# Head transposes with a zero second low half, and the compressed scores taken one unit later

## The edit

In `heads_stage` ScalarE writes both copies of a key's high half in one operation with a broadcast source, and VectorE writes only the first copy of its low half. The second low half is a zero, which GpSimd writes once to each of the two key buffers of the ring; TensorE's first transpose waits for that. In `nsa_stage` `front` moves one unit later, and stands behind `output` and `gated` and ahead of `bias_min`; the step `gated` moves ahead of `bias_min` as well.

```diff
@@ -713,7 +713,16 @@
     def wait_bank_taken(eng, b):
         eng.wait_ge(dve_ev if b % 2 else act_ev, ev_before[b % 2][b // 2 + 1])
 
+    assert len(items) == len(ring)
+    key_slots = [n for n in range(len(items)) if items[n].key]
+    z_ready = sem(name + "_z")
     with nc.Block() as block:
+        @block.gpsimd
+        def _(pool):
+            for i, n in enumerate(key_slots):
+                nc.gpsimd.memset(f32(stage(n)[:, :, 1, 1, :]), 0.0).then_inc(z_ready, 1)
+                pool.wait_ge(z_ready, i + 1)
+
         @block.scalar
         def _(act):
             def evacuate(s):
@@ -729,28 +738,25 @@
                 if s >= 3:
                     act.wait_ge(tr_ready, bank_end[s - 3])
                 src = it.raw(t).rearrange("p (m d) -> p m d", m=it.nm)
-                for dup in range(2 if it.key else 1):
-                    nc.scalar.activation(stage(s)[:, :, 0, dup, :], src, ACT.Copy).then_inc(hi_ready, 1)
+                if it.key:
+                    src = src.unsqueeze(2).to_broadcast([P, it.nm, 2, HD])
+                    nc.scalar.activation(stage(s)[:, :, 0, :, :], src, ACT.Copy).then_inc(hi_ready, 1)
+                else:
+                    nc.scalar.activation(stage(s)[:, :, 0, 0, :], src, ACT.Copy).then_inc(hi_ready, 1)
                 if s >= 2:
                     evacuate(s - 2)
             evacuate(len(seq) - 2)
             evacuate(len(seq) - 1)
-
-        hi_count = []
-        for s, (t, n) in enumerate(seq):
-            hi_count.append((hi_count[-1] if s else 0) + (2 if items[n].key else 1))
-        st_count = hi_count
 
         @block.vector
         def _(dve):
             def lo(s):
                 t, n = seq[s]
                 it = items[n]
-                dve.wait_ge(hi_ready, hi_count[s])
+                dve.wait_ge(hi_ready, s + 1)
                 src = it.raw(t).rearrange("p (m d) -> p m d", m=it.nm)
-                for dup in range(2 if it.key else 1):
-                    nc.vector.tensor_tensor(stage(s)[:, :, 1, dup, :], src,
-                                            f32(stage(s)[:, :, 0, dup, :]), ALU.subtract).then_inc(st_ready, 1)
+                nc.vector.tensor_tensor(stage(s)[:, :, 1, 0, :], src,
+                                        f32(stage(s)[:, :, 0, 0, :]), ALU.subtract).then_inc(st_ready, 1)
 
             def evacuate(s):
                 for b in range(bank_end[s - 1] if s else 0, bank_end[s]):
@@ -771,7 +777,9 @@
         def _(pe):
             for b, (s, blocks) in enumerate(banks):
                 t, n = seq[s]
-                pe.wait_ge(st_ready, st_count[s])
+                pe.wait_ge(st_ready, s + 1)
+                if b == 0:
+                    pe.wait_ge(z_ready, len(key_slots))
                 if b >= 8:
                     wait_bank_taken(pe, b - 8)
                 for i, (m, hl) in enumerate(blocks):
@@ -986,7 +994,7 @@
     HALF = P // 2
 
 
-    OFFSET = {"S": 0, "F": 0, "F2": 1, "E": 2, "N": 3, "I": 4, "I2": 4, "I3": 5, "T": 5, "O": 6, "Z": 7, "G": 7}
+    OFFSET = {"S": 0, "F": 1, "F2": 1, "E": 2, "N": 3, "I": 4, "I2": 4, "I3": 5, "T": 5, "O": 6, "Z": 7, "G": 7}
     FIRST = dict(OFFSET, T=8, O=9, G=10)
     BASE = {c: 0 if c == NT - 1 else 10 + (6 * (NT - 2 - c) + 1 if c < NT - 2 else 0) for c in range(NT)}
 
@@ -1323,18 +1331,21 @@
                     nc.vector.tensor_tensor(rows, rows, sc[:], ALU.add).then_inc(o_done, 1)
                     dve.wait_ge(o_done, o + 1)
 
+            def steps(u, *todo):
+                for step, work in todo:
+                    c = at(step, u)
+                    if c is not None and (step not in ("I", "I2", "I3") or c >= 4):
+                        work(c)
+
             for u in issue[0]:
                 bias_min(u)
             for u in range(NU):
                 if u >= 2:
                     output(u - 2)
+                steps(u, ("G", gated), ("F", front))
                 for n in issue[u + 1]:
                     bias_min(n)
-                for step, work in (("G", gated), ("F", front), ("F2", front2), ("N", norm), ("I", importance),
-                                   ("I2", blocks), ("I3", ranking)):
-                    c = at(step, u)
-                    if c is not None and (step not in ("I", "I2", "I3") or c >= 4):
-                        work(c)
+                steps(u, ("F2", front2), ("N", norm), ("I", importance), ("I2", blocks), ("I3", ranking))
             output(NU - 2)
             output(NU - 1)
 
```

## The program it belongs to

```python
o_cmp, p_cmp = compressed_attention(nq, kc, vc)
sel_idx = select_blocks(p_cmp)
o_slc = selected_attention(nq, k_slc, nkv[3], sel_idx, nsa_slopes)
o_win = window_attention(nq, k_win, nkv[5], nsa_slopes)
g = jax.nn.sigmoid(ng.astype(f32)).astype(x.dtype)
g = g.reshape(B, T, 3, NSA_KV_HEADS, NSA_GROUP).transpose(2, 0, 3, 4, 1)[..., None]
o_nsa = g[0] * o_cmp + g[1] * o_slc + g[2] * o_win

def compressed_attention(q, kc, vc):
    ...
    s = jnp.einsum('bhgtd,bhcd->bhgtc', q, kc).astype(jnp.float32) * scale
    ...
    p = jax.nn.softmax(jnp.where(valid, s, NEG_BIG), axis=-1)
```

## Where the time went without the edit

| what | value |
|---|---|
| median time | 2678.93 us |
| profiled execution, its own time | 2676.33 us |
| span of its profile | 2674.6 us |
| TensorE busy | 2505.7 us (94%) |
| VectorE busy | 1384.2 us (52%) |
| ScalarE busy | 1041.3 us (39%) |
| GpSimd busy | 199.9 us (7%) |
| sparse heads | about 409 to 434 us |
| merged attention | about 434 to 736 us |
| differential heads | about 736 to 769 us |

### Profiler output for the unedited kernel

One profiled execution on the slowest core, in us unless ns is written; L12 is line 12 of the kernel. 1 busy time (PEld: TensorE's weight loads), 2 busy tenths in 40 slices (PEclk: granted clock), 3 DMA queues, 4 the chain that ended last, 5 costly groups with the idle time before them and its releaser, 6 DMA issues. The chain is left out here.

```text
span 2674.6 us, 34491 instructions
## 1 busy us (share of the span) xinstructions
PE 2505.7 (94%) x12812; PEld 2085.4 (78%) x12812; DVE 1384.2 (52%) x2992; ACT 1041.3 (39%) x2406; POOL 199.9 (7%) x205
## 2 busy tenths in 40 slices
PE   8999998999988899989989998888999999999998
PEld 6878777989977688866678887666878888878887
DVE  5244347757698742188837531688653223232335
ACT  4122216556776432178712331445442122131222
POOL 2000101000000211012100001440000000000000
PEclk9999989989999899999999999998999999999999
DMA  4111220000000531100021231012511111111123
GB/s 150 35 48 48 99 66 1 1 1 1 2 1 3 200 105 40 28 13 25 26 73 48 95 126 71 1 60 75 184 68 48 56 48 48 48 48 49 49 70 133
DMA packets 105079, 153.05 MB, mean 57 GB/s; under 512 B 35408, under 2 KB 49872, under 8 KB 104912
## 3 DMA queue, kind: packets, MB, share of 16 engines
q1 hardware_dynamic: 96464, 125.67, 15.2%
q0 software_dynamic: 3840, 12.59, 1.2%
q10 hardware_dynamic: 4608, 12.58, 1.2%
HBM read 121.44 MB, written 29.36 MB: 56 GB/s over the span
## 5 line engine op out<-in xcount | busy, mean ns | idle before, releaser
L202 PE MATMUL banks<-mhT,mmwhi 128*128 128x512 f32 x1024 | 316.2, 390 | 3.9 <-ACT qsq L3112 2.8
L193 PE MATMUL banks<-mmwhi,fT 128*128 128x512 f32 x1024 | 315.7, 390 | 3.8 <-ACT qsq L3112 3.8
L193 PE MATMUL banks<-g1whi,hT 128*128 128x512 f32 (+1 forms) x1024 | 303.3, 380 | 7.7 <-ACT gates L428 2.7
L177 DVE TENSOR_TENSOR mmwlo<-mmwraw,mmwhi 128x512 fp32r<-128x512 f32 x144 | 97.5, 689 | 368.9 <-ACT mmwhi L172 368.8
L172 ACT ACTIVATE mmwhi<-mmwraw 128x512 fp32r<-128x512 f32 x144 | 89.1, 631 | 411.4 <-DMA mmwraw<-in_w_down 207.3
L202 PEld LDWEIGHTS banks<-mhT,mmwhi 128*128 128x128 f32 x1024 | 191.5, 188 | 45.8 <-ACT qsq L3112 4.5
L193 PEld LDWEIGHTS banks<-mmwhi,fT 128*128 128x128 f32 x1024 | 191.7, 188 | 45.3 <-ACT qsq L3112 5.5
L193 PEld LDWEIGHTS banks<-g1whi,hT 128*128 128x128 f32 x1024 | 188.2, 189 | 45.2 <-issue 4.1
L202 PE MATMUL banks<-mhT,mmwlo 128*128 128x512 f32 x512 | 199.3, 389 | 0.0
L193 PE MATMUL banks<-mmwlo,fT 128*128 128x512 f32 x512 | 199.2, 389 | 0.0
L193 PE MATMUL banks<-g1wlo,hT 128*128 128x512 f32 (+1 forms) x512 | 193.8, 378 | 0.0
(11 more groups left out here) (433 smaller groups left out, 5096.2 us busy)
## 6 DMA issues: line engine op xcount, KB each, us to landing
mmwraw<-in_w_up SPq DMA_DIRECT2D x64, 256.0 KB, 2.7
mmwraw<-in_w_down SPq DMA_DIRECT2D x64, 256.0 KB, 2.6
g1wraw<-in_w_in SPq DMA_DIRECT2D x56, 256.0 KB, 2.6
g3wraw<-in_w_in SPq DMA_DIRECT2D x40, 256.0 KB, 2.6
qx<-x_scratch SPq DMA_DIRECT2D x16, 512.0 KB, 6.4
xt<-in_x SPq DMA_DIRECT2D x8, 512.0 KB, 5.2
z_scratch<-zst POOLq DMA_DIRECT2D x16, 256.0 KB, 4.1
cw<-in_cmp_w SPq DMA_DIRECT2D x2, 2048.0 KB, 10.2
```

The costliest lines, as they stand in the source:

```text
L177: self.nc.vector.tensor_tensor(self.lo[n][:, c], self.raw[n][:, c], f32(self.hi[n][:, c]), ALU.subtract)\
L193: ins = self.nc.tensor.matmul(out, l, r[:, c], start=k == 0 and i == 0, stop=k == self.nk[j] - 1 and i == 2)
L202: ins = self.nc.tensor.matmul(out, l[:, col], r, start=k == 0 and i == 0, stop=k == self.nk[j] - 1 and i == 2)
```

## Timing with the edit

The kernel now needs 0.94% less time.

The changed kernel takes 2654.16 us, the median of 4 runs (2653.35 to 2657.56), against 2680.71 us before on the same chip. The ratio, an estimate over these runs and not the quotient of the two medians, is 0.9906 with a 95% interval of 0.9882 to 0.9931. The profiled executions have spans of 2653.1 us after and 2674.6 us before, 21.5 us apart.

The account below looks back on a forecast made before the run. TensorE was taken as the limit of the heads stages and as working nearly without pause in the merged attention. Gains of 5 + 6 = 11 us, all on the path, gave 2668 us, between 2659 and 2679.

Parts of the forecast that it names:

- VectorE's stand at the compressed scores: Merged attention: VectorE's 20.5 us there matter only where they hold TensorE's needed output, 7.3 us in five waits.
- removing it is worth about 6 us: Merged attention: with the scores there one unit later, most of TensorE's 7.3 us wait goes, about 6 us.
- the two heads stages give 5 us: Sparse and differential heads: TensorE becomes the limit, stages fall to about 22.3 and 30.4 us, gains 2.7 and 2.6.
- 3.3 and 2.4 us of fill and drain: Sparse and differential heads: time outside VectorE's work, 3.3 and 2.4 us, expected to remain after the change.
- VectorE was to lose 4.5 and 6.7 us: Sparse and differential heads: one of two identical subtractions per key item goes, 16 x 0.284 and 16 x 0.416 us.
- ScalarE was to lose 3.5 us in each stage: Both heads stages: two copies of 0.316 us become one of about 0.41, 3.5 us; about as much in the second.
- the zeros, written by GpSimd, cost nothing: Heads stages: GpSimd writes the zeros while ScalarE and VectorE prepare the first block, at no cost.
- The way to the other side: Merged attention: exponentials need bias at once, front's 1.4 us at eight tiles costs 11 us, 2690 us; slower chance 0.07.

## Review

### Why the prediction was wrong

The kernel became faster by 26.6 us by the medians, from 2680.71 to 2654.16, where about 11 us were forecast, with 2659 us as the lower end. **The main cause is that the five waits of TensorE in the merged attention cost more than their own length: each was followed by a stretch at half the granted clock, and when the waits went, these stretches went as well.** The stage fell from 301.2 to 282.4 us.

- *That VectorE's stand at the compressed scores matters only where it delays the output that TensorE's values need, and that one unit later this wait goes.* Right. Before, TensorE stood five times for 1.24 to 1.62 us, 7.3 us in all; after, that wait is gone. With the new order of the merged attention alone, and the heads programs as before, the stage took 282.42 us, as with the whole change.
- *That removing it is worth about 6 us.* This is the term that was mis-sized: the wait was priced at its own length, and the low clock behind it at nothing. The stage gave 18.8 us. TensorE's idle time fell by 6.3 us, much as forecast; its busy time fell by 12.6 us at the same 2200 operations, as the granted clock rose from 0.95 to 0.99. In the 6 us behind the first three waits the clock had been 0.50 to 0.51, so 1.2 GHz of 2.4. The experiments show it both ways. With the change in place and five pauses of 1.38 to 1.77 us put back by an unused transfer, the stage took 302.6 us, 20.2 more: the pauses are 8.0 us, and TensorE's busy time rose by 13.5 us at the same operations. With the old order and the waits filled by 55 repeated transposes it took 289.95 us, 11.3 less than before, although VectorE was as late and TensorE did more.
- The Trainium skill, "TensorE: Matmul & The Clock Gate", section "HAM oscillation — how this bites in real kernels", tells of a kernel whose waits each send TensorE back to 1.2 GHz, so that the work behind them is paid at half speed. The trace of the kernel before agrees on this mechanism, with 0.50 behind a wait of 1.41 us; that section's rule of thumb for the length of gap would have let a wait of that length pass, and here the measurement decides.
- *That the two heads stages give 5 us, as TensorE becomes their limit.* They gave 6.4 us, near in sum but not in the parts, so the sum was partly luck. The forecast's own terms, TensorE's 19.19 and 27.75 us with 3.3 and 2.4 us of fill and drain, add up to 22.5 and 30.2 us and not to 22.3 and 30.4; the gains are then 2.5 and 2.9 us, 5.3 in all either way. VectorE was to lose 4.5 and 6.7 us, the removed subtractions at their full length, and lost 2.7 and 5.3, as successive ones had overlapped: 32 of 285 ns occupied 7.7 us in the sparse heads, and the 16 that are left 4.5. ScalarE was to lose 3.5 us in each stage and lost 1.5 and 3.0. So in the sparse heads VectorE stays above TensorE, 19.48 against 17.55 us, TensorE still waits 6.3 us for its low halves (6.1 before), and the stage gave 1.9 us. In the differential heads TensorE does become the limit, idle for 3.0 of 29.40 us, but its busy time, taken as a fixed floor, fell from 28.69 to 26.38, and the stage gave 4.5 us. Its 192 transposes take 296 ns each, as before (297); they overlap more closely, which fits its waits for VectorE falling from 13 to one. With the heads programs alone changed these stages gained 1.5 and 5.3 us, and the kernel took 2676.32 against 2679.84 us, which is within noise.
- *That the zeros, written by GpSimd, cost nothing.* Right: its two operations took 0.21 us each in the sparse heads and 0.32 in the differential ones, begun about when ScalarE began its first copy, and TensorE waited longer, 2.7 and 2.3 us, for the first low half.
- *The way to the other side, the two operations of `front` ahead of the bias holding up ScalarE.* It did not come about: ScalarE's exponentials waited 5.6 us for bias results from 480 to 735 us before, and 4.0 us from 459 to 718 us after. Three waits of TensorE of 0.44 to 0.57 us at its transposes of the exponentials, at 567, 585 and 602 us, are new with the change, and no lower clock followed: it was 1.00 from 455 to 718 us.

What stays open is why a pause is followed by a lower clock in one case and not in another, and what sets how long that lasts. All waits and pauses of 1.24 us and more at these five places were followed by one: in the kernel before, with the heads programs alone changed, and with the pauses of 1.38 to 1.77 us put into the changed kernel. Of five shorter pauses put there, 0.72 to 1.13 us, only that of 1.13 was, and one of 1.11 us was not. The spread between executions has the same root as far as two traces show it: with the same waits the stage took 304.6 us in one and 301.2 in another. Of these 3.4 us, 1.6 came behind the third wait, at a clock of 0.78 against 0.85. As an estimate, another 1.6 came behind the early wait of 1.98 us, with 0.59 against 0.79 over 8 us.

### What to carry to other kernels

Price a wait of TensorE by the granted clock behind it, not by its length: here five waits of 7.3 us cost some 19 us, and the profile showed most of that as busy time. Where TensorE is the limit, look for stretches of a stage in which the granted clock is below full, and at what TensorE waited for just ahead of them. If the wait can't be removed, work that is of no use in its place can still pay: repeated transposes brought 0.31% here.

### What the runs showed of the hardware

A pause of TensorE of 1.24 us, in a stage that keeps it busy for 95% of the time, was followed by a granted clock of 0.72 over the next 6 us, one of 1.41 us by 0.50. Pauses of about 1 us could go either way: two of 1.02 and 1.00 us kept the clock at 1.00, one of 1.13 us brought the stretch behind it to 0.91. With transposes of no use in place of the waits the stage ran at 0.99. The length of the low stretch was not the same in two executions with equal waits: from the third wait to the end of the fourth the mean clock was 0.85 in one and 0.78 in the other. Successive operations of VectorE overlapped: 32 subtractions of 285 ns each occupied 7.7 us.
